# Two weight chunks of the second block's first projection are requested before the norm that ends the first block

### What is the reference?

```python
def first_block(...):
    ...
    x = x + g2 * peer_ffn(h, peer_wq[l], peer_subkeys[l], peer_u[l], peer_v[l])
    return rms_norm(x, norm_final)

def second_block(x, norm_w, w_in, ...):
    h = rms_norm_2(x, norm_w[i])
    proj = h @ w_in[i]
    (g_qkv, g_z, g_b, g_a, r_feat, ...) = _split_cols(proj, SPLIT_SIZES)
    ...
    x = x + merged @ w_out[i]
    return rms_norm_2(x, final_norm_w)
```

### What does the change do?

`norm_rows` gets a list of weight chunks, which SyncE requests behind the gain row inside the norm's block. `project` skips the request of the first two chunks. The weight buffers are therefore allocated before `norm_rows` instead of after it.

```diff
-def project(nc, m, st, acts, kt, w, c0, n, out, source, store=None):
+def project(nc, m, st, acts, kt, w, c0, n, out, source, store=None, asked=0):
...
                 for i, (c, size) in enumerate(work):
-                    m.weights.load(sp, w, c0 + c, size)
+                    if i >= asked:
+                        m.weights.load(sp, w, c0 + c, size)
...
-def norm_rows(nc, m, st, name, x, gain, store=None):
+def norm_rows(nc, m, st, name, x, gain, store=None, ahead=()):
...
                 sp.dma_start(row[:, :], everywhere(gain, D)).then_inc(row_loaded, 16)
+                for w, c, size in ahead:
+                    m.weights.load(sp, w, c, size)
...
-            project(nc, m, st, acts, KD, io["w_in_2"][0], GQKV0, NP_, lambda tt, c, n: pr[:, tt, c:c + n], source)
+            project(nc, m, st, acts, KD, io["w_in_2"][0], GQKV0, NP_, lambda tt, c, n: pr[:, tt, c:c + n], source, asked=2)
...
-        norm_rows(nc, m, st, "block1_norm", st.x, io["norm_final"])
-        m.clear_stage_semaphores()
-
         with ExitStack() as c1:
             m.weights.memory(c1)
+            norm_rows(nc, m, st, "block1_norm", st.x, io["norm_final"], ahead=first_chunks(io["w_in_2"][0], GQKV0))
+            m.clear_stage_semaphores()
```

### What does the profiler show before the change?

The page is one execution under the profiler, slowest core; times in us unless marked ns, Lnnn a source line. Parts: engine busy times, 40 slices in busy tenths (PEclk is TensorE's granted clock), DMA queues, the critical chain, the costliest instruction groups (busy, mean ns, idle before and its releaser), DMA issues. The chain is left out here.

```text
span 4048.0 us, 47898 instructions
## 1 busy us (share of the span) xinstructions
PE 3693.1 (91%) x19883; PEld 2952.1 (73%) x19883; DVE 2423.5 (60%) x3020; ACT 1267.9 (31%) x1349; POOL 230.1 (6%) x385
## 2 busy tenths in 40 slices
PE   7999778999999999999999699787997999899898
PEld 5756457799999999888888578376864776443576
DVE  6855767589776744555555553755545435794464
ACT  3322223334444444343343332212312101100233
POOL 0021010000000000000000000020000211000000
PEclk8899778999999999999999899888998999999899
DMA  9974166366677766666667452203643111554563
GB/s 360 394 241 124 49 247 241 115 210 226 247 255 255 246 237 225 245 238 241 248 233 255 162 192 85 89 6 125 220 170 122 32 43 54 150 152 129 180 240 135
DMA packets 253832, 750.76 MB, mean 185 GB/s; under 512 B 31632, under 2 KB 42980, under 8 KB 217904
## 3 DMA queue, kind: packets, MB, share of 16 engines
q1 hardware_dynamic: 225600, 651.74, 46.4%
q0 software_dynamic: 25552, 89.67, 6.3%
q10 hardware_dynamic: 2464, 6.29, 0.4%
HBM read 692.29 MB, written 54.75 MB: 185 GB/s over the span
## 5 line engine op out<-in xcount | busy, mean ns | idle before, releaser
L2335 DVE TENSOR_TENSOR expert_w_low<-expert_w,expert_w_high 128x2048 fp32r<-128x2048 f32 x256 | 586.7, 2292 | 555.0 <-ACT expert_w_high L2627 554.4
L2627 ACT ACTIVATE expert_w_high<-expert_w 128x2048 fp32r<-128x2048 f32 x256 | 489.5, 1912 | 434.0 <-PE bank L2616 410.5
L2557 PE MATMUL bank<-h_high,expert_w_high 128*128 128x256 f32 x2048 | 583.5, 285 | 8.4 <-DVE expert_w_low L2335 7.4
L2559 PE MATMUL bank<-h_high,expert_w_low 128*128 128x256 f32 x2048 | 580.3, 283 | 0.0
L2558 PE MATMUL bank<-h_low,expert_w_high 128*128 128x256 f32 x2048 | 580.2, 283 | 0.0
L289 DVE TENSOR_TENSOR weights_low<-weights,weights_high 128x1024 fp32r<-128x1024 f32 (+2 forms) x288 | 338.4, 1177 | 342.3 <-ACT weights_high L272 339.3
L272 ACT ACTIVATE weights_high<-weights 128x1024 fp32r<-128x1024 f32 (+2 forms) x288 | 293.8, 1022 | 494.2 <-PE bank L317 404.3
L2557 PEld LDWEIGHTS bank<-h_high,expert_w_high 128*128 128x128 f32 x2048 | 393.9, 192 | 9.3 <-DVE expert_w_low L2335 8.0
L2614 PE MATMUL bank<-expert_w_high,gated_acts_high 128*128 128x512 f32 x1024 | 398.3, 389 | 0.0
L2615 PE MATMUL bank<-expert_w_low,gated_acts_high 128*128 128x512 f32 x1024 | 398.3, 389 | 0.0
L2616 PE MATMUL bank<-expert_w_high,gated_acts_low 128*128 128x512 f32 x1024 | 398.3, 389 | 0.0
(11 more groups left out here) (680 smaller groups left out, 6126.0 us busy)
## 6 DMA issues: line engine op xcount, KB each, us to landing
expert_w<-in_peer_u_dram SPq DMA_DIRECT2D x128, 1024.0 KB, 6.0
expert_w<-in_peer_v_dram SPq DMA_DIRECT2D x128, 1024.0 KB, 4.9
weights<-in_w_in_dram SPq DMA_DIRECT2D x64, 1024.0 KB, 9.7
weights<-in_ada_w_dram SPq DMA_DIRECT2D x88, 512.0 KB, 9.1
weights<-in_w_in_dram SPq DMA_DIRECT2D x64, 512.0 KB, 8.7
weights<-in_w_out_dram SPq DMA_DIRECT2D x32, 1024.0 KB, 14.0
s_gates_w<-in_w_in_dram SPq DMA_DIRECT2D x64, 512.0 KB, 3.7
s_in_w<-in_w_in_dram SPq DMA_DIRECT2D x48, 512.0 KB, 4.1
```

What stands on the lines that cost most here:

```text
L2335: dve.tensor_tensor(wl[:, n % RING, :], w_sb[:, n % RING, :], wh[:, n % RING, :], ALU.subtract).then_inc(wl_ready, 1)
L2557: pe.matmul(o, uh[:, b, k, :], acts.h[:, k, :], start=(k == 0), stop=False)
L2559: mm = pe.matmul(o, ul[:, b, k, :], acts.h[:, k, :], start=False, stop=(k == KD - 1))
L2627: act.activation(wh[:, n % RING, :], w_sb[:, n % RING, :], ACT.Copy).then_inc(wh_ready, 1)
```

### How fast was the old version?

| | before |
|---|---|
| median of three runs | 4052.68 us (4042.58 to 4052.81) |
| the profiled execution, its own time | 4049.91 us |
| its span in the profile | 4048.0 us |
| TensorE busy | 3693.1 us, 91% |
| VectorE busy | 2423.5 us, 60% |
| ScalarE busy | 1267.9 us, 31% |
| bytes moved | 750.76 MB, 185 GB/s over the span |
| granted TensorE clock, mean | 0.939 |

### What did the forecast say?

The prediction took the copy of x, queued behind the weights, to bound the second block's start: 8.8 us later, less perhaps half a microsecond from ScalarE's earlier splits. Sum: 4052.7 + 8.3, 4061 us, range 4050 to 4067.

### Faster or slower?

The edit hardly moved the run time (+0.27%).

With the change the kernel takes 4060.83 us (median of 12 runs, 4056.48 to 4065.5) against 4050.99 us before (12 runs, 4042.58 to 4055.57): a ratio of 1.0027 with a 95% interval of 1.0019 to 1.0036, which is 8 to 15 us slower. The ratio is estimated from all the runs; the two medians alone would give 1.0024. The profiled execution took 4061.11 us, its span is 4059.1 us, and the mean granted clock is 0.937. The instruction counts and the bytes moved are those of before, so no work was added.

The account below looks back on a forecast made before the run.

Parts of the forecast that it names:

- What bounds the place: Second block's start: VectorE, ready at about 2313.1, waits for first weights until 2317.21; about 4 us removable.
- The order of the queue: Projection's start: copy of x queues behind the weights, lands at about 2326.0; first low split 8.8 us later.
- What is given back: Behind the first low split: engines pace the rest, so the shift stays; earlier ScalarE splits return perhaps half a microsecond.
- The held barrier: Norm's barrier: throttled weight issues may hold SyncE back by 0 to 2 us, hidden under the copy.
- The way to the other side: SyncE's queue: transfers share the engines, copy lands by 2313, 4 us gained, 4048.7 us; no chance of its own given.
- The sum: Whole kernel: 4052.7 + 8.3, 4061 us; faster by over 0.3% 3%, within 0.3% 80%, slower by over 0.3% 17%.

### Why was the prediction right?

The change asks for 8.4 MB of weights ahead of the norm that ends the first block. The main cause of the measured loss is that the 2 MB copy of x to DRAM, which can only be issued after that norm, now waits in the same SyncE queue behind those weights. It landed 15.2 us after its issue instead of 7.5, VectorE waited 7.95 us for it before its first low part, and the kernel took 4060.83 us against 4050.99 (ratio 1.0027, 1.0019 to 1.0036).

- **What bounds the place.** The prediction said that before the change the first weights end the wait, and that at most 4 us can be gained. The trace before shows VectorE ready at 2313.1 and starting at 2317.21. With one chunk ahead instead of two the kernel had the weights in time and a copy only a little late, started 2.1 us sooner than before and took 4045.53 us, ratio 0.9990 (0.9981 to 0.9999).
- **The order of the queue.** The prediction said that the copy would land when all bytes ahead of it had passed, 11.5 MB at 389 GB/s and a start of 2.1 us, 31.7 us after the gain row's issue. VectorE started after 31.23 us, so the term was 0.5 us too large. With the order alone changed, both chunks in front of the copy and nothing ahead of the norm, the start moved from 22.9 to 40.6 us and the kernel took 4064.91 us. With the copy issued by ScalarE on its own queue the start moved back from 31.2 to 26.0, and the time from 4060.83 to 4053.94 us. The Trainium skill (DMA: Bandwidth & Descriptors, "Two DMAs through the same engine are not ordered") says that descriptors within one queue of one DMA engine start in order but are pipelined, so that an earlier one need not have finished writing when a later one completes. This case agrees with the order of the starts: in each trace with the copy behind the weights it landed about when their bytes and its own had passed.
- **What is given back.** The prediction allowed half a microsecond for ScalarE's earlier high parts and held that the rest stays, because the engines pace what follows. The shift is 8.3 us at the first low part and 7.6 us when the first chunk leaves the banks (77.9 against 70.3 us after the gain row's issue), so 0.7 us came back; that ScalarE's high parts are the reason isn't shown. From the first chunk's copy to the seventh's the shift stays to within 0.05 us, since the chunks follow at 22.9 us in both kernels.
- **The held barrier.** The prediction let SyncE's throttled requests hold the norm's barrier by 0 to 2 us, hidden under the copy. This is the step whose size was off: the stage started 4.4 us later. The trace of the kernel before already held the size. There the same eight requests, behind the 2 MB copy, kept SyncE for 17.2 us. With the gain row ahead of them in place of the copy, 1.05 MB less at 389 GB/s, an estimate is 14.5 us; with the change they took 14.45. That the delay was hidden was right. With the second chunk requested after the barrier instead of before it, the stage started on time again, and VectorE only waited longer for the copy, 12.6 us instead of 8.0; the kernel took 4059.84 us.
- **The way to the other side.** The prediction's rival was a queue whose transfers share the engines, so that the copy lands by 2313 and 4 us are gained. The copy landed at 2325.8. Sharing was seen only between two queues: with the copy on ScalarE's queue it landed 5.7 us ahead of the last weights, which had been requested 3.5 us before it on SyncE's.
- **The sum.** 8.3 us were forecast for the whole; the traces have 7.6 at the first chunk's end, and the medians 9.8 with an interval of 8 to 15. That 4061 was met to 0.2 us is in part luck: the forecast started from 4052.7 us, the median of three runs, where twelve runs gave 4050.99, and the 1.7 us too many there made up for the 1.5 us too few in the shift. The 2 us between the trace's shift and the medians' aren't explained. They are no larger than the scatter of either kernel, 9 to 13 us from the fastest to the slowest run. A single pair of traces can't settle them either: counted from the first norm's gain row, the shift is 5.4 us when the next stage requests its first bias, and 10.8 us at the last norm's gain row, over stages that the change doesn't touch. In the six profiled executions of this case those stages took between 1500.0 and 1514.0 us.

The Trainium skill (DMA: Bandwidth & Descriptors, "Rules for kernel authors") advises to issue a DMA early and wait on it late. That held here for 4.2 MB, which made the kernel faster, and not for 8.4 MB, which made it slower: among the transfers in the queue, the one whose landing VectorE waited for could only be issued last.

### What carries over to other kernels?

Before a transfer is asked for earlier, look for the next transfer in the same queue that somebody waits for, add up the bytes that will stand ahead of it, and divide by the rate that the trace shows. Ask ahead only about as many bytes as drain before that transfer is issued: here the 11.6 us from the norm's start to the next stage's are worth 4.5 MB at 389 GB/s. The gain row and one chunk, 5.2 MB, were a little more, and the copy landed 9.2 us after its issue instead of 7.5, which still paid; the gain row and two chunks, 9.4 MB, did not. These two points are all that was measured of the limit. Where a late transfer is short and wanted at once, another engine's queue spares it the wait behind the rest, but not the sharing.

### What did the runs show of the hardware?

A request on SyncE isn't always short. In the kernel after, the first three took about half a microsecond each (the shortest 0.43), the fourth 1.83 us and the last of the eight 2.67 us, the time in which 1.05 MB drain at 393 GB/s. So requests that stand in front of a barrier can hold it while their bytes drain: eight requests took 14.45 us, four took 3.58 us. By the end of the eighth about half of the 8.4 MB had drained. This is an estimate: from the gain row's issue to that end are 14.8 us, which less 2.1 us of start and at 389 GB/s are 5.0 MB, and 1.05 of them are the gain row's. Where between four and eight it begins to matter, no run shows.

The stage's last chunk has 16 columns, and in it TensorE's granted clock falls from 2.4 to 1.2 GHz (1.00 to 0.50 in the windows) in all six traces, though the engine is hardly ever idle: 4.7 of 5 us busy or more in each window. The windows of the kernel before (columns as above):

```profile
2500.00:2505.00 5.00, 5.00 (x23) 4.04 (x22) 2.61 (x4) 0.73 (x2) 0.00 (x0) 1.00 0.00 0
2505.00:2510.00 5.00, 4.74 (x30) 3.88 (x28) 0.55 (x3) 0.69 (x3) 0.00 (x0) 0.98 0.00 0
2510.00:2515.00 5.00, 5.00 (x26) 5.00 (x25) 0.41 (x3) 0.46 (x2) 0.00 (x0) 0.50 0.01 3
```

and those of the kernel after:

```profile
2513.00:2518.00 5.00, 4.71 (x30) 3.89 (x29) 0.58 (x3) 0.65 (x3) 0.00 (x0) 1.00 0.00 0
2518.00:2523.00 5.00, 5.00 (x35) 5.00 (x35) 0.50 (x3) 0.69 (x3) 0.00 (x0) 0.73 0.01 3
2523.00:2528.00 5.00, 5.00 (x25) 5.00 (x25) 1.56 (x4) 0.23 (x1) 0.00 (x0) 0.50 0.00 0
```

TensorE ran 512-column products up to about 2507.8 in the trace before and 16-column ones from 2508.06 on. These start 0.11 us apart up to about 2509.8 and 0.21 us apart behind that, as rows of the kernel before show:

```profile
2509.51 0.26 PE L316 MATMUL bank<-weights_low,h_high 128*128 128x16 f32 x1
2509.62 0.26 PE L317 MATMUL bank<-weights_high,h_low 128*128 128x16 f32 x1
...
2510.07 0.36 PE L317 MATMUL bank<-weights_high,h_low 128*128 128x16 f32 x1
2510.28 0.36 PE L315 MATMUL bank<-weights_high,h_high 128*128 128x16 f32 x1
```

So the clock fell 1.8 us after the first 16-column product. In the trace after, those products start at 2516.02 and the clock fell at 2520.3, 4.2 us after. The time from the seventh to the eighth copy out of the banks (VectorE's rows, kernel before and then after) shows what that is worth:

```profile
2501.89 1.29 DVE L835 COPY gdn_rows<-bank 128x512 f32<-128x512 f32 x2
...
2520.02 1.29 DVE L835 COPY gdn_rows<-bank 128x512 f32<-128x512 f32 x2
```

```profile
2509.82 1.29 DVE L836 COPY gdn_rows<-bank 128x512 f32<-128x512 f32 x2
...
2525.72 1.29 DVE L836 COPY gdn_rows<-bank 128x512 f32<-128x512 f32 x2
```

That is 18.13 us against 15.90; the four other kernels have 15.5 to 17.5 us. In this pair of profiles the point at which the clock falls gives 2.2 of the 7.6 us back before the stage ends, although the weights of that chunk had been loaded long before (the DMA share in these windows is 0.00 to 0.01). With one profile per kernel it isn't shown whether the change moves that point or chance does. A small loss is therefore read at a mark shortly behind its cause: at the stage's end it would have been put at 5.4 us.
